# Small loads moved to GpSimd's queue, and keys and values projected 512 columns wide, in a hybrid decoder block

## What was changed

At the head, the six loads of small vectors (conv_w, norm2_w, gdn_norm_w, q_norm_w, k_norm_w, cmp_pe) leave ScalarE's queue. GpSimd issues them once the first piece of weights has landed, and its own small loads go behind its part of the first split. The second half of the first token tile of x is scaled by ScalarE in place of VectorE, and the second piece of the first chunk is rounded ahead of all eight activations that write h_hi. The factor 3/8 moves from the scaling into the mean square.

The four chunks ks, kw, vs, vw, each 256 columns of all 1024 rows, become sv (2 chunks: selected keys and values, 512 columns, one half of the rows each) and wv (the same for the window). The copies out of PSUM go by token tile. The selected keys are normed behind the copies of stage Y4, and the window keys three slots later, their transposes after those of the compressed probabilities. GpSimd waits for the low part of chunk nq 0 before its second product on ET.

```diff
--- before.py
+++ after.py
@@ -53,7 +53,7 @@
 
     out = [("gk", i) for i in range(4)] + [("gq", i) for i in range(4)] + [("gv", i) for i in range(4)]
     out += [("kc", 0), ("vc", 0), ("cmpk", 0), ("cmpk", 1), ("nq", 0), ("nq", 1), ("cmpk", 2), ("nq", 2), ("nq", 3), ("cmpk", 3)]
-    out += [("ks", 0), ("kw", 0), ("cmpv", 0), ("vs", 0), ("cmpv", 1), ("vw", 0), ("cmpv", 2), ("gz", 0), ("cmpv", 3)]
+    out += [("sv", 0), ("sv", 1), ("cmpv", 0), ("wv", 0), ("cmpv", 1), ("wv", 1), ("cmpv", 2), ("gz", 0), ("cmpv", 3)]
     out += [("gz", i) for i in range(1, 4)]
     out += [("mga", i) for i in range(4)] + [("pa", i) for i in range(4)]
     for i in (0, 2):
@@ -70,11 +70,11 @@
 
 CHUNKS = weight_chunks()
 AT = {k: n for n, k in enumerate(CHUNKS)}
-TOKEN_MAJOR = ("ks", "vs", "kw", "vw", "wo")
+TOKEN_MAJOR = ("wo",)
 NO_BANK = ("cmpk", "cmpv", "dn", "gu")
-COPIED = ("gk", "gq", "gv", "nq", "ks", "vs", "kw", "vw", "kc", "vc")
+COPIED = ("gk", "gq", "gv", "nq", "sv", "wv", "kc", "vc")
 UNSPLIT = ("cmpk", "cmpv")
-WIDE_KINDS = ("nq", "gz", "mga", "pa", "mgb", "pb")
+WIDE_KINDS = ("sv", "wv", "nq", "gz", "mga", "pa", "mgb", "pb")
 
 
 def is_wide(n):
@@ -128,7 +128,7 @@
 UNITS = [(h, t) for h in range(HEADS) for t in range(TT)]
 FIRST_UNIT = 2 * AT["gz", 2] + 1
 STAGE_AT = {("gv", 2, 1): "row", ("vc", 0, 0): "kt", ("vc", 0, 1): "vt", ("cmpk", 0, 0): "knT", ("cmpk", 0, 1): "gram", ("cmpk", 1, 1): "kq",
-            ("cmpv", 0, 0): "X4", ("vs", 0, 0): "Y4", ("vs", 0, 1): "T4", ("cmpv", 1, 0): "X5", ("vw", 0, 0): "Y5", ("vw", 0, 1): "T5",
+            ("cmpv", 0, 0): "X4", ("wv", 0, 0): "Y4", ("wv", 0, 1): "T4", ("cmpv", 1, 0): "X5", ("wv", 1, 0): "Y5", ("wv", 1, 1): "T5",
             ("cmpv", 2, 0): "X6", ("gz", 0, 0): "Z6", ("gz", 0, 1): "w0", ("cmpv", 3, 0): "s1", ("gz", 1, 0): "v1", ("gz", 1, 1): "o1"}
 
 
@@ -143,9 +143,9 @@
     return ([("kt", (NB - 1,))] if name == "vt" else []) + [(name, range(NB))]
 
 
-EARLY_SPLIT = {AT["cmpk", 0]: AT["nq", 0], AT["nq", 1]: AT["nq", 2], AT["nq", 3]: AT["ks", 0], AT["kw", 0]: AT["vs", 0],
-               AT["vs", 0]: AT["vw", 0], AT["vw", 0]: AT["gz", 0], AT["gz", 0]: AT["gz", 1]}
-LATE_IN_SLOT = (AT["vs", 0], AT["vw", 0], AT["gz", 0])
+EARLY_SPLIT = {AT["cmpk", 0]: AT["nq", 0], AT["nq", 1]: AT["nq", 2], AT["nq", 3]: AT["sv", 0], AT["sv", 1]: AT["wv", 0],
+               AT["wv", 0]: AT["wv", 1], AT["wv", 1]: AT["gz", 0], AT["gz", 0]: AT["gz", 1]}
+LATE_IN_SLOT = (AT["wv", 0], AT["wv", 1], AT["gz", 0])
 
 
 TAIL = range(AT["gz", 2], AT["pa", 3])
@@ -172,9 +172,9 @@
 
 
 
-W2_K, TURN_KC, TURN_KS, LOGITS_C, TURN_KW, TURN_LC, TURN_PC, W2_V = range(8)
-MISC_SLOTS = {W2_K: (AT["kw", 0], 0), TURN_KC: (AT["vs", 0], 0), TURN_KS: (AT["vs", 0], 1), LOGITS_C: (AT["cmpv", 1], 1),
-              TURN_KW: (AT["vw", 0], 0), TURN_LC: (AT["vw", 0], 1), TURN_PC: (AT["gz", 0], 1), W2_V: (AT["gz", 3], 0)}
+W2_K, TURN_KC, TURN_KS, LOGITS_C, TURN_LC, TURN_PC, TURN_KW, W2_V = range(8)
+MISC_SLOTS = {W2_K: (AT["sv", 1], 0), TURN_KC: (AT["wv", 0], 0), TURN_KS: (AT["wv", 0], 1), LOGITS_C: (AT["cmpv", 1], 1),
+              TURN_KW: (AT["gz", 1], 0), TURN_LC: (AT["wv", 1], 1), TURN_PC: (AT["gz", 0], 1), W2_V: (AT["gz", 3], 0)}
 SOFTMAX_C = (AT["cmpv", 2], 0)
 
 
@@ -188,8 +188,8 @@
 
 
 OUT_PIECES = [(0, slice(0, 512)), (0, slice(512, 1024)), (1, slice(0, 512)), (1, slice(512, 768)), (1, slice(768, 1024))]
-TURN_Q = {(AT["nq", 2], 1): 0, (AT["ks", 0], 0): 1}
-Q_OUT = {(AT["nq", 3], 0): 0, (AT["ks", 0], 1): 1}
+TURN_Q = {(AT["nq", 2], 1): 0, (AT["sv", 0], 0): 1}
+Q_OUT = {(AT["nq", 3], 0): 0, (AT["sv", 0], 1): 1}
 MIX_TURNS = {AT["mgb", 2]: 0, AT["wo", 0]: 1}
 
 
@@ -534,17 +534,23 @@
             nc.gpsimd.memset(kcT[:], 0.0).then_inc(ones_set, 1)
 
             nc.gpsimd.memset(relb[:], 1.0).then_inc(relb_set, 1)
+            nc.gpsimd.memset(flat[:], 0.0).then_inc(flat_zero, 1)
+            pool.wait_ge(raw_first, 16)
+            pool.dma_start(rows_a[:], conv_w[0].rearrange("j (c p) -> (j c) p", p=P)).then_inc(vec_in, 16)
+            pool.dma_start(rows_b[ROW_N2:ROW_N2 + KT, :], norm2_w[0].rearrange("(k p) -> k p", p=P)).then_inc(vec_in, 16)
+            pool.dma_start(rows_b[ROW_GDN:ROW_GDN + 1, :], gdn_norm_w).then_inc(vec_in, 16)
+            pool.dma_start(rows_b[ROW_QN:ROW_QN + 1, :], q_norm_w).then_inc(vec_in, 16)
+            pool.dma_start(rows_b[ROW_KN:ROW_KN + 3, :], k_norm_w[0]).then_inc(vec_in, 16)
+            pool.dma_start(rows_b[ROW_PE:NROWS, :], cmp_pe[0].rearrange("c j d -> (c j) d")).then_inc(vec_in, 16)
+            pool.wait_ge(hi_done, 1)
+            nc.gpsimd.tensor_tensor(w_lo[0][:, KT // 2:, :], raw[0][:, KT // 2:, :], w_hi[0][:, KT // 2:, :].bitcast(f32),
+                                    ALU.subtract).then_inc(second_lo, 1)
             pool.wait_ge(relb_set, 1)
             pool.dma_start(relb[0:REL_BUCKETS, :], rel_bias).then_inc(misc_in, 16)
             pool.dma_start(onehot[:], c_onehot).then_inc(misc_in, 16)
             pool.dma_start(rowvalid[:], c_rowvalid).then_inc(misc_in, 16)
             pool.dma_start(par[:, 0, :], a_log[0:1, :].to_broadcast([P, HEADS])).then_inc(misc_in, 16)
             pool.dma_start(par[:, 1, :], dt_bias[0:1, :].to_broadcast([P, HEADS])).then_inc(misc_in, 16)
-
-            nc.gpsimd.memset(flat[:], 0.0).then_inc(flat_zero, 1)
-            pool.wait_ge(hi_done, 1)
-            nc.gpsimd.tensor_tensor(w_lo[0][:, KT // 2:, :], raw[0][:, KT // 2:, :], w_hi[0][:, KT // 2:, :].bitcast(f32),
-                                    ALU.subtract).then_inc(second_lo, 1)
             for k in range(8):
                 pool.wait_ge(conv_done, k + 1)
                 if k == 4:
@@ -565,6 +571,8 @@
                     nc.gpsimd.tensor_tensor(dst, src, e, ALU.add).then_inc(flat_done, 1)
             pool.wait_ge(stage_cols, 3)
             for b in range(NB):
+                if b == 1:
+                    wait_lo(pool, SPLIT_NO[AT["nq", 0]])
                 pool.wait_ge(et_masked, b + 1)
                 nc.gpsimd.tensor_tensor(problems(ET, b), problems(ET, b), wide_col("rk", b), ALU.mult).then_inc(et_scaled, 1)
             nc.gpsimd.memset(DTb[:], 0.0).then_inc(d_init, 1)
@@ -624,12 +632,6 @@
                 act.wait_ge(act_step, count[0])
 
             act.dma_start(rows_b[ROW_N1:ROW_N1 + KT, :], norm1_w[0].rearrange("(k p) -> k p", p=P)).then_inc(n1_in, 16)
-            act.dma_start(rows_a[:], conv_w[0].rearrange("j (c p) -> (j c) p", p=P)).then_inc(vec_in, 16)
-            act.dma_start(rows_b[ROW_N2:ROW_N2 + KT, :], norm2_w[0].rearrange("(k p) -> k p", p=P)).then_inc(vec_in, 16)
-            act.dma_start(rows_b[ROW_GDN:ROW_GDN + 1, :], gdn_norm_w).then_inc(vec_in, 16)
-            act.dma_start(rows_b[ROW_QN:ROW_QN + 1, :], q_norm_w).then_inc(vec_in, 16)
-            act.dma_start(rows_b[ROW_KN:ROW_KN + 3, :], k_norm_w[0]).then_inc(vec_in, 16)
-            act.dma_start(rows_b[ROW_PE:NROWS, :], cmp_pe[0].rearrange("c j d -> (c j) d")).then_inc(vec_in, 16)
             def split_hi_halves(n):
                 act.wait_ge(raw_early[n - 1], 16)
                 if n >= NSPL:
@@ -659,14 +661,15 @@
             nc.scalar.activation(xn_sb[:, 1, :], x_sb[:, 1, :], ACT.Square, accum_out=scol["c"][:, 2:3]).then_inc(xss, 1)
             act.wait_ge(root_in, 2)
             nc.scalar.activation(scol["x"][:, 5:6], scol["x"][:, 1:2], ACT.Sqrt).then_inc(roots, 1)
+            act.wait_ge(rstd_ready, 1)
+            nc.scalar.activation(xn_sb[:, 0, 512:], x_sb[:, 0, 512:], ACT.Copy, scale=scol["x"][:, 2:3]).then_inc(xn_late, 1)
             act.wait_ge(pre_pe, 1)
             nc.scalar.activation(cols_b[:, ROW_N1:ROW_N1 + KT], ps[7][:, P + ROW_N1:P + ROW_N1 + KT], ACT.Copy).then_inc(n1_cols, 1)
             act.wait_ge(raw_first, 16)
             nc.scalar.activation(w_hi[0][:, 0:2, :], raw[0][:, 0:2, :], ACT.Copy).then_inc(first_hi, 1)
+            act.wait_ge(raw_second, 16)
+            nc.scalar.activation(w_hi[0][:, 2:KT // 2, :], raw[0][:, 2:KT // 2, :], ACT.Copy).then_inc(first_hi, 1)
             for k in range(KT):
-                if k == 2:
-                    act.wait_ge(raw_second, 16)
-                    nc.scalar.activation(w_hi[0][:, 2:KT // 2, :], raw[0][:, 2:KT // 2, :], ACT.Copy).then_inc(first_hi, 1)
                 if k == 4:
                     act.wait_ge(raw_in[0], 16)
                     nc.scalar.activation(w_hi[0][:, KT // 2:, :], raw[0][:, KT // 2:, :], ACT.Copy).then_inc(hi_done, 1)
@@ -741,15 +744,6 @@
                             nc.scalar.activation(cin[k % 2][:, a, CONV - 1:CONV - 1 + SEQ], part, ACT.Copy)
                         ins = nc.scalar.activation(cacc[k % 2][:, a, :], part, ACT.Copy, scale=tap(k, a, CONV - 1))
                     ins.then_inc(copied, 1)
-                elif kind in ("ks", "kw"):
-                    j = 0 if kind == "ks" else 1
-                    nc.scalar.activation(key_tok[:, j, :, :].rearrange("p a d -> p (a d)"), stream_ps[u % 2][:], ACT.Copy).then_inc(copied, 1)
```

(46 more changed lines are left out.)

## What the kernel has to compute

```python
h = rmsnorm(x, norm1_w[l])
proj = h @ w_in[l]
(gq, gk, gv, gz, ga, gb, nq, nkv, ngate, mgate) = jnp.split(proj, offsets, axis=-1)
y_a = gated_deltanet(gq, gk, gv, gz, ga, gb, conv_w[l], a_log[l], dt_bias[l], gdn_norm_w[l])
y_b = native_sparse_attention(nq, nkv, ngate, cmp_pe[l], cmp_w1[l], cmp_w2[l], q_norm_w[l], k_norm_w[l], rel_bias)
...
# in native_sparse_attention: six parts of 256 columns, 2 groups of 128 each
kc_raw, vc_raw, ks, vs, kw, vw = [t.reshape(b_, s_, g_, dh) for t in jnp.split(kv_in, 6, axis=-1)]
kc = rmsnorm(compress(kc_raw, cmp_pe[0], cmp_w1[0], cmp_w2[0]), k_norm_w[0])
vc = compress(vc_raw, cmp_pe[1], cmp_w1[1], cmp_w2[1])
ks = rmsnorm(ks, k_norm_w[1])   # selected keys
kw = rmsnorm(kw, k_norm_w[2])   # window keys
...
# in gated_deltanet: a unit lower triangular system per head and chunk
sol = lax.linalg.triangular_solve(a_mat + jnp.eye(c), rhs, left_side=True, lower=True, unit_diagonal=True)
```

## Baseline

| What | Value |
|---|---|
| Median time | 566.81 us |
| Time of the profiled execution | 566.37 us |
| Span of the profile | 564.5 us |
| TensorE busy | 558.6 us (99%) |
| VectorE busy | 387.6 us (69%) |
| ScalarE busy | 308.8 us (55%) |
| GpSimd busy | 71.7 us (13%) |
| TensorE on the chain that ended last | 96% |
| Granted TensorE clock | 1.0 throughout |

### Profiler output for the unedited kernel

How to read it: one execution, slowest core, us unless ns; L and a number is a source line. 1 busy time by engine, 2 the same in 40 slices (tenths; PEclk the granted TensorE clock), 3 DMA queues, 4 the chain that set the end, 5 groups by cost and what they waited for, 6 DMA issues and landing times.

```text
span 564.5 us, 9628 instructions
## 1 busy us (share of the span) xinstructions
PE 558.6 (99%) x3791; PEld 488.9 (87%) x3791; DVE 387.6 (69%) x619; ACT 308.8 (55%) x525; POOL 71.7 (13%) x84
## 2 busy tenths in 40 slices
PE   9999999999999999999999999999999999999997
PEld 8999999887998898788888888898888888888885
DVE  6879977858574635899774575666666656657564
ACT  5767668625545546564745443465545454454541
POOL 4021210962610000026000000000000000000000
PEclk9999999999999999999999999999999999999999
DMA  8945576276996450443353565654657576656722
GB/s 270 285 149 158 169 213 224 69 241 196 228 224 195 150 204 24 146 150 114 112 189 110 154 219 173 195 154 149 202 172 222 158 215 184 189 173 201 198 101 74
DMA packets 97398, 98.16 MB, mean 174 GB/s; under 512 B 4882, under 2 KB 79815, under 8 KB 97354
## 3 DMA queue, kind: packets, MB, share of 16 engines
q1 hardware_dynamic: 95040, 93.63, 53.9%
q0 software_dynamic: 1808, 2.78, 2.7%
q10 hardware_dynamic: 506, 1.14, 0.6%
HBM read 96.39 MB, written 1.84 MB: 174 GB/s over the span
## 4 chain that ended last, share of the span: by engine, by line
PE 96%; DVE 2%; ACT 1%; issue 0%; DVEq 0%; POOL 0%; ACTq 0%; POOLq 0%
PE ps L1531 19%; PE ps L1533 18%; PE ps L1532 18%; PE ps L1644 14%; PE ps L1647 7%; PE ps L1536 5%; PE ps L1765 4%; PE ps L1928 2%; PE ps L1902 2%; PE ps L1619 1%; PE ps L1549 1%; PE ps L1791 1%; PE ps L1800 1%; PE ps L1925 1%; DVE out_sb L1524 0%; PE ps L1694 0%
## 5 line engine op out<-in xcount | busy, mean ns | idle before, releaser
L1030 DVE TENSOR_TENSOR w_lo<-raw,w_hi 128x2048 fp32r<-128x2048 f32 x74 | 171.4, 2317 | 94.3 <-ACT w_hi L651 94.3
L651 ACT ACTIVATE w_hi<-raw 128x2048 fp32r<-128x2048 f32 x74 | 141.6, 1913 | 77.1 <-PE ps L1533 71.0
L1644 PE MATMUL ps<-h_both,w_hi 128*128 128x512 f32 x352 | 122.5, 396 | 0.2 <-issue 0.2
L1647 PE MATMUL ps<-h_both,w_lo 128*128 128x256 f32 x352 | 91.1, 279 | 0.3 <-DVE h_both L1056 0.3
L1644 PEld LDWEIGHTS ps<-h_both,w_hi 128*128 128x128 f32 x352 | 63.8, 188 | 13.7 <-issue 1.5
L1531 PE MATMUL ps<-w_hi,h_both 128*128 128x512 f32 (+1 forms) x192 | 70.9, 369 | 0.3 <-DVE zs L1385 0.2
L1647 PEld LDWEIGHTS ps<-h_both,w_lo 128*128 128x128 f32 x352 | 66.3, 188 | 4.0 <-issue 0.6
L1533 PE MATMUL ps<-w_hi,h_both 128*128 128x512 f32 (+1 forms) x192 | 68.1, 355 | 0.0
L1532 PE MATMUL ps<-w_lo,h_both 128*128 128x512 f32 (+1 forms) x192 | 68.0, 354 | 0.0
L1531 PE MATMUL ps<-h_both,w_hi 128*128 128x256 f32 x208 | 59.5, 286 | 0.2 <-issue 0.2
L1532 PE MATMUL ps<-h_both,w_hi 128*128 128x256 f32 x208 | 58.8, 283 | 0.0
(11 more groups left out here) (384 smaller groups left out, 971.1 us busy)
## 6 DMA issues: line engine op xcount, KB each, us to landing
raw<-in_w_in SPq DMA_DIRECT2D x29, 1024.0 KB, 5.3
raw<-in_w_gate SPq DMA_DIRECT2D x22, 512.0 KB, 4.0
raw<-in_w_up SPq DMA_DIRECT2D x22, 512.0 KB, 5.2
raw<-in_w_down SPq DMA_DIRECT2D x11, 1024.0 KB, 4.9
raw<-in_cmp_w SPq DMA_DIRECT2D x8, 1024.0 KB, 6.4
raw<-in_w_proj_a SPq DMA_DIRECT2D x4, 1024.0 KB, 5.0
raw<-in_w_proj_b SPq DMA_DIRECT2D x4, 1024.0 KB, 5.0
raw<-in_w_out SPq DMA_DIRECT2D x4, 1024.0 KB, 5.0
```

The lines of the kernel that those rows point to most:

```text
L651: nc.scalar.activation(w_hi[s % NSPL][:], raw[RAW_OF[n]][:], ACT.Copy).then_inc(hi_done, 1)
L1030: nc.vector.tensor_tensor(w_lo[s % NSPL][:], raw[RAW_OF[n]][:], w_hi[s % NSPL][:].bitcast(f32), ALU.subtract).then_inc(lo_done, 1)
L1644: cross = lambda stop: pe.matmul(banks[part][:], hi[:, k, part * P:(part + 1) * P], h_both[:, :, k, :], start=(k == 0), stop=stop)
L1647: end = pe.matmul(banks[part][:, 0:SEQ], lo[:, k, part * P:(part + 1) * P], h_hi[:, k, :], start=False, stop=False)
```

## On the chip

The kernel needs nearly the same time, 0.14% less.

The changed kernel takes 565.94 us (median of 18 runs, 565.24 to 567.44); the kernel before, run beside it on the same chip, 566.73 us (18 runs, 566.1 to 568.36). The ratio is 0.9986, with a 95% interval of 0.9979 to 0.9992: 0.8 us less, between 0.45 and 1.2 us. The profiled execution took 566.27 us, its span is 564.4 us.

What follows compares the result with a forecast made beforehand. TensorE was taken to set the pace, with GpSimd's chain ending together with it at the solve's first level. 0.7 + 0.4 - 0.2 = 0.9 us of 566.8, perhaps 1.1 us, gave 565.7 us, range 564.3 to 567.2 us.

Steps and rivals of the forecast that it cites:

- One half of the wide saving: Ahead of the solve's first level: 0.7 us, probably lost because TensorE would wait there for GpSimd's last transfer.
- the other: Behind the solve's first level: 0.7 us less from the wider keys and values, which should stay.
- the gain of the head: At the kernel's start: rounding moved into an idle gap, ScalarE scaling, small transfers not competing with x; 0.4 us less.
- a wait that was charged with 0.2 us: Before the second product on ET: GpSimd held until VectorE's split ends at 108.9 us, mostly held up anyway; 0.2 us.
- The wide matmuls: Keys and values around the solve's first level: 192 narrow matmuls become 96 wide, 23.0 against about 21.6 us, 1.4 us less.
- the forecast's own two steps: Matmul times on the chain of waits: 0.12 us for 256 columns, 0.23 us for 512.
- the way to 568.2 us: Late loads delay row transposes 1 us, GpSimd's new wait delays the solve's transfers 1.5 us; slower by over 0.2%: 0.18.
- the early rounding: At the head: the 0.63 us split of the second piece moves from between the activations into an idle gap.
- the small loads: At the head: they no longer compete with x; issued from about 7.6 to 11 us, landing just before transposes at 15.33.

## Looking back

### Why the prediction was right, and where not

The changed kernel takes 565.94 us against 566.73 us, and 565.7 us was forecast from a start at 566.8 us, a gain of 1.1 us; measured were 0.8 us, between 0.45 and 1.2 us. That is within 0.2% of the time before, for which the forecast had a chance of 0.37, and not the gain of over 0.2% to which it gave 0.45. The total came near, but its terms did not. One half of the wide saving was all but written off and was kept, the other came out at half of its size, the gain of the head was lost again, and a wait that was charged with 0.2 us showed no cost. That these errors cancelled in part is luck.

**The main cause.** The gain is that of the keys and values projected 512 columns wide: 96 matmuls in place of 192. With that part alone the kernel took 0.998 of the time before (0.9968 to 0.9992). In the traces TensorE takes 0.47 us less from the transposes of the solve's right-hand sides to the first level of the triangular solve (51.43 against 51.90 us, both without a wait), and 0.33 us less from there to a mark 70 us on (69.7 against 70.06 us): 0.80 us. The new head by itself, without GpSimd's new wait, took 0.9995 of the time before (0.9985 to 1.0005).

**The wide matmuls, forecast as 0.7 us in each half.** The mechanism was right; the size was 0.47 and 0.33 us. The first error is in the sum. 96 matmuls at the 0.23 us that was read are 22.1 us and not 21.6 us, so by the forecast's own two steps the gain is 1.0 us and not 1.4 us. 21.6 us needs a step of 0.225 us, which the row does not give. The rest is in the entry into and the exit from each run of matmuls. The first step behind the small matmuls of the level is 0.23 us narrow and 0.34 us wide. In that half slot 24 narrow steps with their ends took 3.07 us (159.34 to 162.41 us) and 12 wide ones 2.95 us (159.41 to 162.36 us). Over all eight half slots, with their ends, the narrow matmuls took 11.97 us ahead of the level and 12.06 us behind it, the wide ones 11.50 and 11.66 us: 0.47 and 0.40 us. So the half ahead is accounted for; 0.07 us behind the level were not followed.

**The first half, forecast as lost in a wait for the blocks that GpSimd brings back from DRAM.** This is the step that failed. The wait is real: in the profiles before and after, the level started 0.09 us behind the landing of the last block (157.24 and 157.33 us, 157.31 and 157.40 us). With half of the blocks left out they had landed 4.92 us before it, and nothing waited. But the wait is a matter of each execution and not of the change. Against the profiles without it, the three with narrow projections show 0.33, 0 and 0 us of it, the four with wide ones 0.39, 0.24, 0 and 0 us. TensorE's arrival and the landing lie within half a microsecond of each other, and one profile with 0.25 us of idle time was taken for a fixed bound. The half that had been written off was kept, 0.47 us, in the profiles without the wait, and 0.42 us between the means of all of them.

**The wait of GpSimd ahead of its second product, charged with 0.2 us.** No run changed it by itself, but the traces show no cost at the end of its chain. The last transfer was issued at 150.95 us with the wait and at 151.04 us before, though the products ended 0.7 us later. Counted from the same mark on TensorE, it was issued 44.87 to 45.36 us behind it in three kernels with the wait, and 44.75 to 45.94 us in four without. The delay of 1.5 us that was named as part of the way to 568.2 us did not come.

**The head, forecast at 0.4 us.** The forecast had the early rounding right: four activations run in a row, and from TensorE's first product to the transposes of the small rows the new head takes 5.21 us where it does not wait, the old one 5.50 us in two profiles of three. It had the small loads wrong in two ways. x did not land sooner (4.07, 4.44 and 4.16 us with the old head, 4.16, 4.43, 4.43 and 4.21 us with the new). And GpSimd's loads, forecast to land just before they are needed, land just after in three profiles of four, where TensorE waits 0.39, 0.31 and 0.45 us for the last of them. With the six loads back on ScalarE's queue and the rest of the change kept there was no such wait, and the kernel took 0.9977 of the time before (0.9967 to 0.9986), against 0.9986 (0.9979 to 0.9992) with the whole change. So the way to a longer time by which late loads hold up these transposes was there, at 0.3 to 0.45 us and not at 1 us. From x to the transposes the three kernels with the old head take 11.65 us on average (11.36 to 11.87), the four with the new one 11.31 us (11.18 to 11.42): 0.34 us less. Most of that difference is not in the pair of profiles before and after (11.36 and 11.32 us) but in two with the old head, in which the first weights landed late, and why they did so was not shown.

**What no term had.** 0.43 us are lost at 49 us. VectorE starts one split 0.53 us behind ScalarE where it was 0.09 us, and TensorE stands for 0.63 us in place of 0.21 us. What decides it is that the new head has one VectorE instruction less ahead of that split. With one more put in, the changed kernel shows 0.10 us and 0.21 us and takes 0.9979 of the time before (0.997 to 0.9988); with one taken out, the kernel before shows 0.51 us and 0.62 us.

The sum by the stretches: -0.80 (wide), -0.34 (head, an average with the scatter told above), +0.43 (the late start) gives -0.71 us, against -0.79 us measured. The same terms give -1.14 us for the kernel with one instruction more (0.9979, that is 1.2 us) and -0.80 us for the wide part alone (0.998, that is 1.1 us), each within its interval. These intervals are 1 us wide and more, so they test such a sum only roughly.

### What to carry to other kernels

Price a wider matmul by whole runs of it, with their first and last steps, and not by the step inside a run alone; and where a gain is a small difference of two large sums, a step read to 0.01 us is too coarse, as 96 of them carry up to 0.5 us of rounding. A wait of a few tenths in one profile between two chains that end close together is no bound: look at a second profile before a gain is written off there. Where a small change near the start moves an idle time far behind it, in instructions that it does not touch, shift the engine's stream by one instruction before any other explanation is built.

### What the runs showed of the hardware

One instruction more or less at the very start of VectorE's stream moved the start of an instruction some 57 instructions later by 0.43 us: 0.09 to 0.11 us behind what it waited for in three profiles, 0.51 to 0.53 us in five. It depends on nothing else that was changed: it is the same with narrow and wide projections, with the loads on either queue, and with the old and the new head. VectorE had been idle for about 3 us before it.

The traces say where the delay sits. VectorE's wait instruction ahead of the split is met on time in all eight, 0.04 us behind the end of ScalarE's part. The split starts 0.07 us behind that instruction in the three and 0.48 to 0.49 us behind it in the five.

The traces also have the transfers that bring in instructions. In each of the five, one of 8 KB on queue q14 starts 0.66 us behind the start of that split (at 40.09 us in the changed kernel, 39.83 to 40.46 us in the others). The three have none there, and one 1.29 to 1.31 us behind the start of the split before it instead (at 31.69 us in the kernel before). The only other one on q14 near by does not go with the delay: it stands at 37.95 to 38.99 us in the four kernels that issue the six loads on ScalarE's queue, and at 45.93 to 46.19 us in the four that don't. So one instruction more or less moves such a transfer by about 8 us, from behind one split to behind the other, and the late start goes with it. This speaks for a block of instructions that ends at that split, but the transfer bears no name of an engine and starts only after the split did, so the split does not wait for it. What VectorE does in that half microsecond no run here shows. The Trainium skill, in Runtime: NRT & Kernel Launch, section Instruction fetch mechanics, says that an engine's instructions are refilled in blocks while the current one runs, and that the cost of crossing a block's boundary is mostly hidden. If it is such a boundary, the 0.43 us here are a case in which it is not hidden, and TensorE waited for it.

The last of the 16 KB transfers of the diagonal took 6.20 us and 6.36 us from issue to landing while weights were loading, before and after, and 6.06 to 6.39 us in all seven kernels with the whole solve. The time of its issue behind the same mark on TensorE scatters more, by 1.2 us (44.75 to 45.94 us). The two together decide whether the first level of the solve waits.

In the kernel with half of the diagonal left out, TensorE stood for 2.58 us up to 171.56 us, and the granted clock was 0.5 in place of 1.0 (1.2 in place of 2.4 GHz) from 172.1 to 175.6 us. The wait and the time lost at half the clock (2.6 us and half of 3.4 us) make up the 4.3 us by which its stretch behind the level is longer than in the other wide kernels (74.04 against 69.74 us).
